# Values of group 0, first chunk, projected among the opening's key steps; last group and the forget gate's sums reordered

## What was changed

The first value chunk of group 0 is projected two steps at a time in the first four tile slots of key chunk 2. Its weights come by an earlier load, have a buffer of their own for the high half, and are split on ScalarE before chunk 2 and on GpSimd; the queries' weights are loaded and split later. Group 0 then projects value chunks 1 to 3, and puts all its `values` beside the last key chunk of group 1. The forget gate's running sums go to the bank `po` after the denominators' sum, and VectorE reads them and builds `decay` ahead of `finish_group(0)`. In the last group the gate's weights are split before the scores are taken, the y and W_out splits are in another order, the spread of the maxima comes two steps earlier, and the denominators' sum comes after four of the eight y slices of the output product.

```diff
 def projection_jobs():
-    for ch in range(NC):
-        jobs.append(("K", 0, ch))
-    jobs.append(("Q", 0, 0))
+    jobs += [("K", 0, 0), ("K", 0, 1), ("V", 0, 0), ("K", 0, 2), ("K", 0, 3), ("Q", 0, 0)]
...
+        def hi_of(b):
+            return w_hi[:, hi_slot(b)] if hi_slot(b) < 2 else first_v[:, 0]
...
         def w_lo_on_dve(b):
-            return b > 0 and (b % 2 == 0 or b == 1)
+            return b > 0 and b != 2 and (b % 2 == 0 or b == 1)
...
@@ sync
             load_x(2)
+            load_block(2)
...
-            load_block(1)
             sp.wait_ge(ada_rows, 1)
             sp.wait_ge(ada_acc, PIECES * KT)
             load_x(3)
+            load_block(1)
@@ gpsimd
             for t in range(NC * KT):
+                if t == PAIRED:
+                    split_lo(2)
@@ scalar, opening
             inverse_deviation(2)
+            take_k(0, 0)
+            split_hi(2)
             normalize(2, range(TPC))
-            take_k(0, 0)
+            take_k(0, 1)
...
+                if ch == 2 and k == KT - 3:
+                    take_v(0, 0)
...
             take_z(1)
-            split_hi(2)
             take_q(0)
@@ scalar, last group
+            split_hi(block_of("G", g))
             for t in range(FIRST_TILES):
                 take_scores(g, t)
-                if t == TPC:
-                    split_hi(block_of("G", g))
...
-            for n in range(HALF):
-                split_wo_hi(n)
-            exponentials(g, range(2))
+            split_wo_hi(0)
+            split_wo_hi(1)
             take_v(g, 2)
-            exponentials(g, range(2, 10))
+            exponentials(g, range(4))
+            split_wo_hi(2)
+            exponentials(g, range(4, 8))
+            split_wo_hi(HALF - 1)
+            exponentials(g, range(8, 10))
             split_wo_hi(HALF)
@@ vector, group 0
+                if g == 0:
+                    take_running_sums()
                 if kinds[g] == "A":
                     mix_maps(g)
...
+                if g == 0:
+                    add_gate(0)
...
+                if g == 0:
+                    decay_columns()
                 finish_group(g)
...
-                if g == 0:
-                    decay_columns()
-                    add_gate(0)
@@ tensor, opening
                 if t + AHEAD < NC * KT:
                     transpose_x(t + AHEAD)
+                if ch == 2 and k < KT // 2:
+                    project("V", 0, 0, steps=range(2 * k, 2 * k + 2))
+                if ch == 3 and k == 1:
+                    turn_v(0, 0)
                 key_products(t)
@@ tensor, group 0
+                if g == 0:
+                    project("K", 1, 0)
+                    project("K", 1, 1)
+                    spread_sum(0)
+                    running_sums()
+                    project("K", 1, 2)
+                    project("Q", 1)
+                    project("K", 1, 3, between=two_values)
@@ tensor, last group
-                if k == 5:
+                if k == 3:
                     spread_max(g)
...
-            spread_sum(g)
...
             for y in range(GROUPS - 1):
+                if y == HALF:
+                    spread_sum(g)
                 for hf in range(2):
                     out_half(0, y, hf)
```

More of the change, by code:

```diff
@@ L99, in projection_jobs @@
     jobs = []
-    for ch in range(NC):
-        jobs.append(("K", 0, ch))
-    jobs.append(("Q", 0, 0))
+    jobs += [("K", 0, 0), ("K", 0, 1), ("V", 0, 0), ("K", 0, 2), ("K", 0, 3), ("Q", 0, 0)]
     for g in range(GROUPS - 1):
-        jobs += [("V", g, ch) for ch in range(NC)] + [("G", g, 0)]
+        jobs += [("V", g, ch) for ch in range(0 if g else 1, NC)] + [("G", g, 0)]
         jobs += [("K", g + 1, ch) for ch in range(NC - 1)] + [("Q", g + 1, 0), ("K", g + 1, NC - 1)]
@@ L110, in misc_uses @@
 def misc_uses():
-    uses = [("ZT", 0, pair) for pair in range(NC // 2)]
+    uses = [("ZT", 0, 0), ("VT", 0, 0), ("ZT", 0, 1)]
     for g in range(GROUPS):
-        uses.append(("VT", g, 0))
+        if g:
+            uses.append(("VT", g, 0))
         if 1 <= g <= A_HEADS:
@@ L119, in misc_uses @@
         uses.append(("DN", g, 0))
-        if g == 0:
-            uses.append(("CS", 0, 0))
     return uses
@@ L155, in hi_slot @@
     if g == 0:
-        return 0 if kind == "V" else 1
+        return 2 if kind == "V" else 1
     return 1 - keys_in if kind == "V" else keys_in
@@ L216, in build @@
         v_t = sb("v_t", [P, 2, CH])
+        with ExitStack() as shared:
+            first_v = shared.enter_context(nc.sbuf_tensor("first_v", [P, GROUPS // 4, KT, P], F32R))
         y_t = sb("y_t", [P, GROUPS, NQ])
@@ L307, in build @@
         lf_ready = sem("lf_ready")
+        sums_done = sem("sums_done")
         cs_read = sem("cs_read")
@@ L452, in h_split, with split_rank @@
             return h_ready_d if mine else h_ready_p, sum(lo_on_dve(u) == mine for u in range(t + 1))
+        def split_rank(b):
+            return (0, 2, 1)[b] if b < 3 else b
         def w_lo_on_dve(b):
-            return b > 0 and (b % 2 == 0 or b == 1)
+            return b > 0 and b != 2 and (b % 2 == 0 or b == 1)
         def w_split(b, part):
@@ L522, in misc_read @@
             kind, a, b = MISC[n]
-            return {"ZT": (z_ready, b + 1), "VT": (v_ready, NC * a + b + 1), "CS": (cs_read, 1),
+            return {"ZT": (z_ready, b + 1), "VT": (v_ready, NC * a + b + 1),
                     "SS": (ss_read, a + 1), "DN": (dn_read, a + 1),
@@ L582, in load_gate @@
                 sp.dma_start(gate_w, w_gate[k, :, half * CH:(half + 1) * CH]).then_inc(gate_w_in, 16)
-            for b in range(2, 7):
+            for b in range(3, 7):
                 load_block(b)
@@ L642, in split_lo @@
                     ks = w_part(part)
-                    pool.wait_ge(w_hi_done, 2 * b + part + 1)
-                    pool.tensor_tensor(w_lo[:, b % 3, ks], w_raw[:, b % 3, ks], w_hi[:, hi_slot(b), ks].bitcast(F32), ALU.subtract).then_inc(w_ready_p, 1)
+                    pool.wait_ge(w_hi_done, 2 * split_rank(b) + part + 1)
+                    pool.tensor_tensor(w_lo[:, b % 3, ks], w_raw[:, b % 3, ks], hi_of(b)[:, ks].bitcast(F32), ALU.subtract).then_inc(w_ready_p, 1)
             def split_h(t):
@@ L719, in split_hi @@
                 for part in range(2):
-                    act.activation(w_hi[:, hi_slot(b), w_part(part)], w_raw[:, b % 3, w_part(part)], ACT.Copy).then_inc(w_hi_done, 1)
+                    act.activation(hi_of(b)[:, w_part(part)], w_raw[:, b % 3, w_part(part)], ACT.Copy).then_inc(w_hi_done, 1)
             def modulate(t):
@@ L822, in _ @@
                         inverse_deviation(ch + 1)
-                    take_k(0, ch - 1)
                     if ch == 2:
                         take_z(0)
+                    else:
+                        take_k(0, 2)
                 if ch + 1 < NC and 3 <= k < 2 + TPC:
                     normalize(ch + 1, range(k - 2, k - 1))
+                if ch == 2 and k == KT - 3:
+                    take_v(0, 0)
                 if ch + 1 < NC and k == KT - 2:
@@ L870, in _ @@
                     split_hi(block_of("G", g))
-                take_v(g, 0)
+                    take_v(g, 0)
+                else:
+                    take_v(0, 1)
+                    split_hi(block_of("K", 1))
                 for t in range(FIRST_TILES, NTT):
                     take_scores(g, t)
-                take_v(g, 1)
+                take_v(g, 1 if g else 2)
                 if 1 <= g <= A_HEADS:
@@ L877, in _ @@
                 exponentials(g, range(2))
-                take_v(g, 2)
+                take_v(g, 2 if g else 3)
                 exponentials(g, range(2, 10))
-                take_v(g, 3)
-                split_hi(block_of("K", g + 1))
+                if g:
+                    take_v(g, 3)
+                    split_hi(block_of("K", g + 1))
                 exponentials(g, range(10, NTT))
@@ L894, in _ @@
             g = GROUPS - 1
+            split_hi(block_of("G", g))
             for t in range(FIRST_TILES):
                 take_scores(g, t)
-                if t == TPC:
-                    split_hi(block_of("G", g))
             take_v(g, 0)
             gate_exponential(g)
-            for t in range(FIRST_TILES, NTT):
+            for t in SCORE_BATCHES[3]:
                 take_scores(g, t)
-                if NTT // 2 <= t < NTT - 1:
-                    split_y_hi(t - NTT // 2)
+            for y in range(GROUPS - 1):
+                split_y_hi(y)
+            for t in SCORE_BATCHES[4]:
+                take_scores(g, t)
             take_v(g, 1)
-            for n in range(HALF):
-                split_wo_hi(n)
-            exponentials(g, range(2))
+            split_wo_hi(0)
+            split_wo_hi(1)
             take_v(g, 2)
-            exponentials(g, range(2, 10))
+            exponentials(g, range(4))
[3 more added lines that the diff above has]
+            exponentials(g, range(8, 10))
             split_wo_hi(HALF)
@@ L982, in split_w_lo @@
```

(84 more changed lines are left out.)

## The program it belongs to

```python
h   = LN(x) * (1 + scale) + shift             # x: 2048 x 1024, scale/shift/gate = Linear(SiLU(c))
P   = h @ W_in                                # 1024 -> 4 A heads and 8 B heads: q, k, v, gate, and 8 forget logits
yA  = DiffAttention(P_A) * SiLU(gate_A)       # two softmax maps, one minus lam times the other, RMS norm
yB  = ForgettingAttention(P_B) * SiLU(gate_B) # logits + cf[q] - cf[k]
out = LN(alpha * x + gate * (concat(yA, yB) @ W_out))
cf  = cumsum(log_sigmoid(bf + b_forget))      # over the sequence: the decay
```

## Where the time went without the edit

| | us |
|---|---|
| time, median of 3 runs (lowest to highest) | 643.37 (643.04 to 643.86) |
| profiled execution, its own time | 645.87 |
| its span, slowest core (all cores 636.9 to 644.1) | 644.1 |
| TensorE busy | 597.1 (93%) |
| VectorE busy | 397.1 (62%) |
| ScalarE busy | 242.0 (38%) |
| GpSimd busy | 193.4 (30%) |

### One profiled run, no edit

One profiled execution on the slowest core, in us unless ns is written; L12 is line 12 of the kernel. 1 busy time (PEld: TensorE's weight loads), 2 busy tenths in 40 slices (PEclk: granted clock), 3 DMA queues, 4 the chain that ended last, 5 costly groups with the idle time before them and its releaser, 6 DMA issues.

```text
span 644.1 us, 9721 instructions; the slowest of 8 cores (636.9 to 644.1 us)
## 1 busy us (share of the span) xinstructions
PE 597.1 (93%) x3482; PEld 482.5 (75%) x3482; DVE 397.1 (62%) x963; ACT 242.0 (38%) x574; POOL 193.4 (30%) x205
## 2 busy tenths in 40 slices
PE   0699799999899999999999999999999999989694
PEld 0376458888688888888888878887878787877583
DVE  4888765667558945985598657426622672326746
ACT  1667644431225023512341255125602560247400
POOL 0256571260018101710172016201620162016900
PEclk9979899999899999999999999999999999989797
DMA  8999001020202020302020202010101020129301
GB/s 247 333 299 305 13 5 62 0 83 1 81 15 87 16 98 1 100 16 99 2 99 16 82 2 65 2 65 2 66 2 65 2 66 2 34 63 272 92 1 65
DMA packets 22864, 47.11 MB, mean 73 GB/s; under 512 B 2336, under 2 KB 6688, under 8 KB 22816
## 3 DMA queue, kind: packets, MB, share of 16 engines
q1 hardware_dynamic: 22816, 46.48, 22.8%
HBM read 45.42 MB, written 1.05 MB: 72 GB/s over the span
## 4 chain that ended last, share of the span: by engine, by line
PE 84%; DVE 5%; POOL 4%; DMA 2%; ACT 2%; issue 2%; SPq 1%; DVEq 0%; POOLq 0%; ACTq 0%
PE proj L1463 20%; PE proj L1464 19%; PE proj L1465 19%; PE st L1557 6%; PE po L1604 3%; DMA w_ada_sb<-in_w_ada 2%; PE po L1610 2%; PE misc L1589 2%; PE st L1396 1%; POOL h_lo L651 1%; POOL acc_den L681 1%; POOL late_hi_r L686 1%; PE misc L1405 1%; PE po L1582 1%; PE proj L1492 1%
## 5 line engine op out<-in xcount | busy, mean ns | idle before, releaser
L1463 PE MATMUL proj<-h_hi,w_hi 128*128 128x512 f32 (+1 forms) x608 | 244.3, 402 | 2.4 <-POOL w_lo L644 2.4
L1464 PE MATMUL proj<-h_lo,w_hi 128*128 128x512 f32 (+1 forms) x608 | 226.7, 373 | 0.0
L1465 PE MATMUL proj<-h_hi,w_lo 128*128 128x512 f32 (+1 forms) x608 | 226.6, 373 | 0.0
L1463 PEld LDWEIGHTS proj<-h_hi,w_hi 128*128 128x128 f32 x608 | 116.1, 191 | 24.9 <-issue 8.6
L1465 PEld LDWEIGHTS proj<-h_hi,w_lo 128*128 128x128 f32 x608 | 116.2, 191 | 20.3
L1464 PEld LDWEIGHTS proj<-h_lo,w_hi 128*128 128x128 f32 x608 | 116.4, 191 | 15.4 <-issue 1.1
L644 POOL TENSOR_TENSOR w_lo<-w_raw,w_hi 128x512 fp32r<-128x512 f32 x32 | 40.4, 1283 | 262.8 <-ACT w_hi L720 240.3
L681 POOL TENSOR_TENSOR acc_den<-scores,acc_den 128x448 f32<-128x448 f32 (+6 forms) x104 | 81.6, 785 | 14.9
L742 ACT ACTIVATE k_t<-proj 128x512 f32<-128x512 f32 x32 | 19.1, 597 | 148.4 <-PE proj L1465 144.4
L1147 DVE TENSOR_TENSOR st<-st,table 128x32 f32<-128x32 f32 (+1 forms) x128 | 26.6, 208 | 56.9 <-PE st L1557 56.6
L984 DVE TENSOR_TENSOR w_lo<-w_raw,w_hi 128x512 fp32r<-128x512 f32 x32 | 26.8, 877 | 50.6 <-ACT w_hi L720 50.6
(11 more groups left out here) (211 smaller groups left out, 793.4 us busy)
## 6 DMA issues: line engine op xcount, KB each, us to landing
w_raw<-in_w_blocks SPq DMA_DIRECT2D x32, 512.0 KB, 3.5
w_ada_sb<-in_w_ada SPq DMA_DIRECT2D x32, 256.0 KB, 12.5
early_hi<-in_x SPq DMA_DIRECT2D x8, 512.0 KB, 10.9
y_t<-in_w_gate SPq DMA_DIRECT2D x16, 256.0 KB, 2.8
late_lo<-in_x SPq DMA_DIRECT2D x4, 512.0 KB, 10.3
late_hi<-in_w_out SPq DMA_DIRECT2D x4, 512.0 KB, 6.8
late_lo<-in_w_out SPq DMA_DIRECT2D x4, 512.0 KB, 7.8
y_t<-in_x SPq DMA_DIRECT2D x2, 512.0 KB, 9.8
```

The source lines that it names most:

```text
L1463: pe.matmul(out_ap, w_hi[:, hi_slot(b), k, :], hi, start=(k == 0), stop=False)
L1464: pe.matmul(out_ap, w_hi[:, hi_slot(b), k, :], lo, start=False, stop=False)
L1465: ins = pe.matmul(out_ap, w_lo[:, b % 3, k, :], hi, start=False, stop=(k == KT - 1))
```

## Measured

The edit saved 1.7% of the run time.

| | before | after |
|---|---|---|
| time, median (lowest to highest), us | 643.62 (643.04 to 645.84) | 633.13 (632.60 to 633.57) |
| ratio, 95% interval | 1 | 0.983 (0.9805 to 0.9856) |
| profiled execution, own time, us | 645.87 | 632.76 |
| spans of the 8 cores, us | 636.9 to 644.1 | 627.2 to 630.9 |

The kernel is 10.5 us faster. The forecast was 632.0 us, 628.5 to 636. The profiled execution of before was itself 2.3 us above its median, so the two traces differ by 13.1 us, more than the medians do.

The account below looks back on a forecast made before the run. TensorE was taken to bound the kernel, busy 597.1 of 644.1 us. The terms 5.4 + 0.5 - 2 + 1.5 + 5.7 = 11.1 us, from 643.4, gave 632.3, rounded to 632.0 us, range 628.5 to 636.

Parts of the forecast that it names:

- The denominators' sum behind four y slices: Last group: four y slices, 24 matmuls or 5.4 us, cover the denominators' wait; with the clock, 5.7 us gained in all.
- The wait of 4.95 us: Last group: TensorE's wait for the denominators, read from the profile before and taken as covered by four y slices.
- the booked 1 us for the clock: Last group: the clock of 0.69 around the denominators' wait no longer slows the next matmuls, another 1 us.
- The gate's weights split before the scores: Last group: splitting the gate's weights first removes most of TensorE's 2.4 us wait for low weights, 1.5 us gained.
- The last y slice in time under the three that follow: Last group: the last y slice should be ready in time under the three that follow; no gain of its own.
- I book the whole 5.4 us and 0.5 us for the clock: Opening, key chunk 2: the value chunk's 5.4 us counted as saved whole, plus 0.5 us for a clock kept up.
- the ways to end slower: Opening, group 0, last group: value steps delay transposes, GpSimd's split delays low halves, last y slice late: 646 us; slower 0.03.
- part of it would delay transposes: Opening, key chunk 2: four slots hold 1.36 us each, part in idle time, part delaying transposes, given back by the clock.
- a new wait of 2 us for the first key weights of group 1: Group 0: TensorE arrives near 127.7 us, the low half only about 129.8 us; a loss of 2 us.
- The decay's move: Group 0: the move keeps VectorE about as late for group 1 as before; nothing booked.
- the front was forecast at 3.9 us: Opening and group 0: 5.4 us of values plus 0.5 us for the clock, less the new wait of 2 us.
- the last group was forecast at 7.2 us: Last group: 1.5 us from the gate's weights split first plus 5.7 us from the denominators' sum after four y slices.

## Afterwards

### Why the prediction was right in its total and wrong in its parts

The time was forecast at 632.0 us and came out at 633.1. The parts missed in opposite directions: the opening was booked too high, the last group too low.

**Main cause: the last group.** TensorE stood idle there for GpSimd's sum of the denominators (4.7 to 6.8 us) and for the low half of the gate's weights (2.4 us), and most of both went away. With the reorder of the last group alone the kernel takes 632.0 us, 0.9833 of before (0.9811 to 0.9856); with everything else of the change alone (below: the front, that is the opening, group 0 and the forget gate's sums) it takes 0.9995 of before (0.9985 to 1.0006). The 10.5 us are the last group's. In the traces that stage went from 75.0 to 64.3 us.

- *The denominators' sum behind four y slices, booked at 5.7 us.* Right in mechanism, too small. GpSimd's summing is no faster; TensorE has 24 matmuls of the output product to do meanwhile. Moved alone it brought 6.9 us. The wait became 1.2 us on all cores, and the sum's 36 matmuls, which had followed the wait at half clock (1.2 of 2.4 GHz), took 1.7 us instead of 3.2. Two things made the booking small. The wait of 4.95 us was read on a core whose granted clock had been 0.81 ahead of it. On such cores TensorE came about 1 us later to the wait and GpSimd was done up to 1 us sooner; the cores at full clock there waited 6.8 us, and so did all eight with the front alone changed. And the booked 1 us for the clock left out that the sum's own small matmuls, too, stood in the slow stretch, 1.5 us.
- *The gate's weights split before the scores, booked at 1.5 us.* Right in mechanism, too small. The wait of 2.4 us for their low half vanished whole, and with it a half-clock stretch that three of eight cores had run from the end of this wait on while only the sum was moved (stage of 68.7 to 68.9 us against 67.4 on the others). A wait of 0.6 us for a copied value chunk vanished with it, and the wait for the sum fell by another 0.5 us. The stage became 3.2 us shorter (67.4 to 64.2 us, medians) than with the sum moved alone. Neither the gate's split nor the small reorderings beside it were run alone, so their shares are read from the waits and not shown by a run each.
- *The last y slice in time under the three that follow.* Held: no output matmul waits.

**The step that failed: "I book the whole 5.4 us and 0.5 us for the clock"** for the value chunk hidden in key chunk 2. The opening should have ended 0.5 us sooner and ended 4.1 us later (105.6 against 101.5 us to the scores of group 0, medians of the stages added up), so 1.3 us of the booked 5.9 were left.

- 2.6 us of it is a late start of chunk 2, and its cause was not in the forecast's sum; among the ways to end slower the forecast had GpSimd's weight split holding back low halves, but not VectorE. The split of the new weights was put on GpSimd at a moment when GpSimd was idle (5.70 us in the trace of before), but VectorE was running a chain of dependent 4-column operations there. Beside GpSimd's 1.25 us operations three of them took 1.2 us each instead of 0.16, two beside the new split and one beside the low half of a tile, and the chain ended at 64.7 instead of 61.5 us. With the split held back until the chain was done, the two were back at 0.17 us, the tiles started at 63.7 us (64.0 before the change), and the kernel ran in 628.8 us (two runs), 0.9775 of before. The Trainium skill, page "SBUF — State Buffer", section "SBUF: two separate sides", says that GpSimd and a VectorE instruction that has two SBUF inputs (against GpSimd work that reads SBUF) or is in a 2-port perf mode take one shared port pair under an exclusive lock, for the whole instruction. The trace agrees: the three operations of VectorE end within 0.04 us of the ends of GpSimd's, on all eight cores.
- The clock did not give back what was booked. On core 3 TensorE stood idle for 2.5 us ahead of the late transposes, and then ran the first of them at half clock: 12 transposes in 2.79 us, before 1.50. The mean over chunk 2 was 0.83 on that core and 0.89 on core 4, which had shown 0.89 before as well. With the split held back it was 1.00 on all eight cores, and the loop over the tiles of chunks 2 and 3 took 38.5 us instead of 39.0.
- That loop itself cost 1.5 us more than before (39.0 against 37.5 us). Even at full clock, with the split held back, it takes 38.5 us, against 36.1 us on the cores of before that saw no half-clock stretch: of 5.4 us of value work 3.0 us were hidden and 2.4 us were not. The forecast had said itself that part of it would delay transposes, and then booked the whole.

**Group 0: a new wait of 2 us for the first key weights of group 1.** Right: 2.35 us measured, behind VectorE's subtractions as forecast. Its rows added up give nearer 2.3 than 2 us: the subtractions' end at 129.80 us, less 0.69 for the copy that falls away, and 0.95 for the low half make 130.06 us, not 129.8, against 127.7. Group 0 is 3.7 us shorter, which is 5.4 less that wait, with 0.6 us to spare.

**The decay's move: nothing booked.** Nearly right as work: VectorE is nearly as late for group 1 as it was, and TensorE's wait for the scores there went from 1.9 to 1.4 us. But in the trace of before that wait was followed by a half-clock stretch on six of eight cores (stage of 68.3 to 69.1 us, 66.8 on the other two), and after by none (66.3 us on all). Three of eight cores now have it after the new wait in group 0 instead (62.0 to 62.2 us against 60.6). The decay's move was not run alone, so its share in this is not shown; the whole front together is worth 0.05%, with an interval that spans zero.

So the front was forecast at 3.9 us (5.4 + 0.5 - 2) and brought about none, and the last group was forecast at 7.2 us and brought 10.5. That the total was close is luck: the two errors nearly cancelled.

### What to carry to other kernels

An engine that is idle is not free if it shares something with the one that sets the pace. Before work is moved into GpSimd's idle time, look at what VectorE does there: here each link of a chain of small dependent operations took as long as a GpSimd operation (0.16 to 1.2 us), while a longer operation beside it grew less (1.53 to 2.50 us for the normalisation, once the split had been moved beside it). Move a blocking reduction behind work that is ready anyway before trying to speed the reduction up, and count with the wait the half-clock stretch behind it. Check a sum of gains part by part: here only the kernels with one part alone showed that the most elaborate part of the change was worth nothing as it stood. One more wait, which holds back GpSimd's split, made it worth something: 628.8 us against 632.0 with the last group alone changed. And read a wait on several cores before booking it: the 4.95 us of one core were 6.8 us on the cores that ran at full clock ahead of it.

### What was not expected of the hardware

- A 4-column VectorE operation grew from 0.16 to 1.22 us beside GpSimd's work on 128x512, also in the form with a single tensor input (the TENSOR_SCALAR on `newton`, 0.17 to 1.22 us).
- A wait of about 2 us (1.9 in group 1 before, 2.35 in group 0 after) in the middle of dense work was followed by a half-clock stretch on some cores (six and three of eight) and not on others, with the same program; the wait of 1.4 us in group 1 after was followed by none. After the wait in group 0 the granted clock of core 3 is 0.79 over 8 us, that of core 0, which waited 2.35 us as well, 1.00:

```profile
134.00:142.00 8.00, 5.65 (x20) 4.38 (x20) 6.73 (x17) 4.49 (x16) 7.00 (x8) 0.79 0.36 99
```

```profile
134.00:142.00 8.00, 5.65 (x26) 4.70 (x26) 6.73 (x15) 4.02 (x15) 6.87 (x8) 1.00 0.40 99
```

Each such stretch costs about 1.6 us (group 0 in 62.2 against 60.6 us, group 1 in 68.4 against 66.8 us, the loop of the opening in 37.7 against 36.1 us). The stretches add up on a core: in the traced execution with the sum alone moved, the slowest core (635.5 us, against 632.0 to 633.4 on the others) was one of the two that had drawn three of them.
